# High and low activations of the MLP's first product in one matmul of 512 columns

**Profile.** The page is one execution under the profiler, slowest core; times in us unless marked ns, Lnnn a source line. Parts: engine busy times, 40 slices in busy tenths (PEclk is TensorE's granted clock), DMA queues, the critical chain, the costliest instruction groups (busy, mean ns, idle before and its releaser), DMA issues.

```text
span 642.6 us, 9093 instructions
## 1 busy us (share of the span) xinstructions
PE 617.6 (96%) x3391; PEld 515.0 (80%) x3391; DVE 474.3 (74%) x660; ACT 341.8 (53%) x581; POOL 39.5 (6%) x65
## 2 busy tenths in 40 slices
PE   3699999999999999999999999999999999999997
PEld 2367875677889989998977788788789899899985
DVE  4638998898778978889897898766786555455455
ACT  3437632658654354445458688666954453444440
POOL 3030011000000101010100000000000000000000
PEclk9699999999999999999999999999999999999999
DMA  8999599678488998999982665344476555556501
GB/s 287 387 356 395 180 318 384 224 247 277 156 284 316 376 366 306 351 363 337 360 320 82 246 197 196 133 126 155 132 267 225 171 182 188 191 196 196 196 0 65
DMA packets 59084, 156.43 MB, mean 243 GB/s; under 512 B 2818, under 2 KB 3312, under 8 KB 59056
## 3 DMA queue, kind: packets, MB, share of 16 engines
q1 hardware_dynamic: 47296, 112.41, 49.9%
q0 software_dynamic: 11760, 43.67, 19.2%
HBM read 155.02 MB, written 1.05 MB: 243 GB/s over the span
## 4 chain that ended last, share of the span: by engine, by line
PE 82%; DVE 10%; DMA 3%; issue 2%; ACT 2%; SPq 0%; DVEq 0%; ACTq 0%
PE ps L503 14%; PE ps L504 14%; PE ps L505 14%; PE ps L700 7%; PE ps L699 7%; PE ps L698 7%; PE ps L510 4%; PE ps L511 3%; PE ps L512 3%; DMA arena<-in_ada_w_dram 3%; DVE w_lo L1433 1%; DVE spare L1433 1%; DVE ada_acc L1450 1%; PE ps L607 1%; PE ps L622 1%
## 5 line engine op out<-in xcount | busy, mean ns | idle before, releaser
L1051 ACT ACTIVATE w_hi<-w_raw 128x1024 fp32r<-128x1024 f32 x180 | 189.2, 1058 | 205.0 <-PE ps L505 107.0
L1433 DVE TENSOR_TENSOR w_lo<-w_raw,w_hi 128x1024 fp32r<-128x1024 f32 x180 | 217.9, 1222 | 94.5 <-ACT w_hi L1051 94.3
L699 PE MATMUL ps<-a_lo,w_hi 128*128 128x256 f32 x384 | 108.7, 283 | 0.0
L700 PE MATMUL ps<-a_hi,w_lo 128*128 128x256 f32 x384 | 108.7, 283 | 0.0
L698 PE MATMUL ps<-a_hi,w_hi 128*128 128x256 f32 x384 | 108.6, 283 | 0.0
L503 PE MATMUL ps<-w_hi,m_hi 128*128 128x512 f32 x256 | 100.4, 392 | 0.0
L504 PE MATMUL ps<-w_lo,m_hi 128*128 128x512 f32 x256 | 99.8, 390 | 0.0
L505 PE MATMUL ps<-w_hi,m_lo 128*128 128x512 f32 x256 | 99.7, 389 | 0.0
L503 PE MATMUL ps<-w_hi,a_hi 128*128 128x512 f32 x224 | 92.7, 414 | 5.1 <-DVE a_lo L1587 5.1
L504 PE MATMUL ps<-w_lo,a_hi 128*128 128x512 f32 x224 | 88.3, 394 | 0.0
L505 PE MATMUL ps<-w_hi,a_lo 128*128 128x512 f32 x224 | 88.3, 394 | 0.0
(11 more groups left out here) (202 smaller groups left out, 708.9 us busy)
## 6 DMA issues: line engine op xcount, KB each, us to landing
w_raw<-in_mlp_w_dram SPq DMA_DIRECT2D x64, 1024.0 KB, 5.5
ada_raw<-in_ada_w_dram POOLq DMA_DIRECT2D x40, 1024.0 KB, 6.7
w_raw<-in_gla_w_in_dram SPq DMA_DIRECT2D x12, 1024.0 KB, 14.7
w_raw<-in_moba_w_in_dram SPq DMA_DIRECT2D x12, 1024.0 KB, 7.3
ada_raw<-in_ada_w_dram SPq DMA_DIRECT2D x4, 1024.0 KB, 13.2
arena<-in_ada_w_dram SPq DMA_DIRECT2D x4, 1024.0 KB, 14.3
w_raw<-in_gla_w_out_dram SPq DMA_DIRECT2D x4, 1024.0 KB, 9.3
w_raw<-in_moba_w_out_dram SPq DMA_DIRECT2D x4, 1024.0 KB, 5.0
```

The lines of the kernel that those rows point to most:

```text
L699: mm(o, w_hi[:, u, w], a_lo[:, a, :], start=False, stop=False)
L700: z = mm(o, w_lo[:, u, w], a_hi[:, a, :], start=False, stop=u == 3 and k == 1)
L1051: A(dst, w_raw[:, c // 2, c % 2], ACT.Copy).then_inc(hi_made, 1)
L1433: V.tensor_tensor(out, w_raw[:, c // 2, c % 2], w.bitcast(F32), ALU.subtract).then_inc(lo_made, 1)
```

**Timings so far.**

| | before |
|---|---|
| median of 3 runs | 643.22 us (643.02 to 643.33) |
| span of the profiled execution | 642.6 us |
| TensorE busy | 617.6 us, 96% |
| TensorE's weight loads busy | 515.0 us, 80% |
| VectorE busy | 474.3 us, 74% |
| ScalarE busy | 341.8 us, 53% |
| GpSimd busy | 39.5 us, 6% |
| DMA, mean over the span | 243 GB/s |

**Task.**

```python
def sq_relu_mlp(h, w1, w2):
    return jnp.square(jax.nn.relu(h @ w1)) @ w2
...
        x = x + g1 * y
        h = rms_norm(x, norm_mlp_g[i]) * (1 + sc2) + sh2
        x = x + g2 * sq_relu_mlp(h, mlp_w1[i], mlp_w2[i])
```

**Modification.** The high and low activations now lie side by side in one tile, a_both. In `up`, one matmul multiplies w_hi with both at once, 512 columns, and fills a whole bank: the first half is high x high, the second half low activations x high weights. The product with w_lo adds to the first half alone, as before. The two halves must then be added: ScalarE copies the second half from PSUM to SBUF (low_half), VectorE adds the first half to it and writes relu_c, and ScalarE applies relu in place in SBUF, where before it took relu straight from PSUM. The additions stand in VectorE's order after the fourth low weight of a step. TensorE waits for the sums, where it waited for the relus.

```diff
@@ -92,8 +92,8 @@
         ada_raw = sb("ada_raw", [P, 2, KC // 2, COLS])
         ada_acc = sb("ada_acc", [P, ADA_ACC, COLS])
         x = sb("x", [P, TB, D])
-        a_hi = sb("a_hi", [P, KC, SEQ], F32R)
-        a_lo = sb("a_lo", [P, KC, SEQ], F32R)
+        a_both = sb("a_both", [P, KC, 2, SEQ], F32R)
+        a_hi, a_lo = a_both[:, :, 0], a_both[:, :, 1]
         m_hi = sb("m_hi", [P, HC, SEQ], F32R)
         m_lo = sb("m_lo", [P, HC, SEQ], F32R)
         gates = sb("gates", [P, 2, D])
@@ -143,6 +143,7 @@
         relu = area(4 * K1, TB, COLS)
         relu_c = area(4 * K1, HC, SEQ)
         relu_2 = area(2 * K1, TB, COLS)
+        low_half = area(2 * K1, HC, SEQ)
         sq = area(5 * K1, HC, SEQ)
 
         g_v = area(0, TB, D)
@@ -225,6 +226,7 @@
         mod_p, mod_row_ok = sem("mod_p"), sem("mod_row_ok")
         gate_p, gate_ok = sem("gate_p"), sem("gate_ok")
         sc_arg, sc_ok = sem("sc_arg"), sem("sc_ok")
+        sum_ok, half_ok = sem("sum_ok"), sem("half_ok")
         x_new = sem("x_new")
         ms_ok = sem("ms_ok")
         ss_ok, ln_ok, r0_ok, xn_ok = sem("ss_ok"), sem("ln_ok"), sem("r0_ok"), sem("xn_ok")
@@ -294,6 +296,10 @@
         def in_bank(n, tb):
             return 4 + 2 * (n % 2) + tb
 
+        def sums_before(l):
+
+            return 1 + l * 2 * (NJ - 2)
+
         def y_bank(mlp, half, tb):
             return 4 + 2 * tb + half if mlp else 2 * half + tb
 
@@ -695,9 +701,9 @@
                             o = ps[:, c, 0:SEQ]
                             for k in range(2):
                                 w, a = slice(k * COLS + c * P, k * COLS + (c + 1) * P), 2 * u + k
-                                mm(o, w_hi[:, u, w], a_hi[:, a, :], start=u == 0 and k == 0, stop=False)
-                                mm(o, w_hi[:, u, w], a_lo[:, a, :], start=False, stop=False)
-                                z = mm(o, w_lo[:, u, w], a_hi[:, a, :], start=False, stop=u == 3 and k == 1)
+                                mm(ps[:, c, :], w_hi[:, u, w], a_both[:, a], start=u == 0 and k == 0, stop=u == 3 and k == 1)
+                                z = mm(o, w_lo[:, u, w], a_hi[:, a, :], start=False, stop=u == 3 and k == 1,
+                                       skip_group_check=True)
                         z.then_inc(unit_used, 1)
 
                 def down(u0, j, first, side={}):
@@ -720,13 +726,14 @@
                 pe.wait_ge(sq_ok, 2 * m0 + 2)
                 down(base + 8, 0, True, {0: lambda: turn(1)})
                 pe.wait_ge(sq_ok, 2 * m0 + 4)
+                pe.wait_ge(relu_ok, 2 * m0 + 4)
                 with pe.Fori(1, NJ - 1) as j:
-                    pe.wait_ge(relu_ok, 2 * j + 2 * m0 + 2)
+                    pe.wait_ge(sum_ok, 2 * j + sums_before(l) - 2)
                     up(8 * j + base + 4)
                     down(8 * j + base + 8, j, False)
 
                 j, u0 = NJ - 1, base + 4 * (2 * NJ - 1)
-                pe.wait_ge(relu_ok, 2 * (m0 + j) + 2)
+                pe.wait_ge(sum_ok, sums_before(l) + 2 * (NJ - 2))
                 for i in range(2):
                     fin_gate(12 * l + 10 + i, i)
                 if l + 1 < DEPTH:
@@ -1355,9 +1362,11 @@
                 def hidden(j, u_done):
 
                     act.wait_ge(unit_used, u_done)
-                    act.wait_ge(sq_ok, 2 * (m0 + j))
                     for b in range(2):
-                        A(relu_c[:, 2 * b:2 * b + 2], ps[:, 2 * b:2 * b + 2, 0:SEQ], ACT.Relu).then_inc(relu_ok, 1)
+                        A(low_half[:, 2 * b:2 * b + 2], ps[:, 2 * b:2 * b + 2, SEQ:2 * SEQ], ACT.Copy).then_inc(half_ok, 1)
+                    for b in range(2):
+                        act.wait_ge(sum_ok, 2 * j + sums_before(l) + b - 3)
+                        A(relu_c[:, 2 * b:2 * b + 2], relu_c[:, 2 * b:2 * b + 2], ACT.Relu).then_inc(relu_ok, 1)
                     for b in range(2):
                         act.wait_ge(relu_ok, 2 * (m0 + j) + b + 1)
                         squares_of(j, b, relu_c[:, 2 * b:2 * b + 2])
@@ -1872,11 +1881,21 @@
                         V.tensor_tensor(m_lo[:, 2 * b:2 * b + 2], sq[:, 2 * b:2 * b + 2],
                                         m_hi[:, 2 * b:2 * b + 2].bitcast(F32), ALU.subtract).then_inc(m_ok, 1)
 
+                def sums(j):
+
+                    dve.wait_ge(sq_ok, 2 * (m0 + j))
+                    for b in range(2):
+                        c = slice(2 * b, 2 * b + 2)
+                        dve.wait_ge(half_ok, 2 * j + l * 2 * (NJ - 2) + b - 3)
+                        V.tensor_tensor(relu_c[:, c], ps[:, c, 0:SEQ], low_half[:, c], ALU.add).then_inc(sum_ok, 1)
+
                 def step(u0, j, first=False, more=True, adas=()):
                     for c in range(8 if more else 4):
                         lo(u0 + c, c)
                         if c == 1:
                             hidden(j, u0 - 4, first)
+                        if c == 3 and not first:
+                            sums(j + 1)
                         if c in adas:
                             ada()
 
@@ -1959,6 +1978,7 @@
 
             V.memset(eps[:, :], EPS)
             V.memset(ones[:, :], 1.0).then_inc(set_up, 1)
+            V.memset(m_lo[:, 0, 0:1].bitcast(F32), 0.0).then_inc(sum_ok, 1)
             link(V.memset(sel[:, :], 0.0))
             for k in range(4):
                 z = V.memset(sel[32 * k:32 * k + 1, :], 1.0)
```

**Outcome.** The kernel now needs 0.89% more time.

| | before | changed |
|---|---|---|
| median | 643.28 us (643.02 to 643.59, 4 runs) | 649.14 us (648.37 to 650.06, 4 runs) |
| span of the profiled execution | 642.6 us | 646.6 us |
| TensorE busy | 617.6 us | 617.0 us |
| VectorE busy | 474.3 us | 487.2 us |
| ScalarE busy | 341.8 us | 354.4 us |

The changed kernel is slower: 1.0089 of the time before, 95% interval 1.0075 to 1.0103.

The account below looks back on a forecast made before the run. The prediction took TensorE to bound the kernel in both MLP loops and summed 643.2 - 4.9 (merged matmuls) + 0.8 (first-layer delays) = 639.1 us, range 637.8 to 641.3.

Parts of the forecast that it names:

- TensorE bounds both loops, so its issue time is what counts.: Both MLP loops: TensorE is busy 40.00 us in 40 us stretches, at granted clock 1.00, so its issue time is counted.
- One matmul of 512 columns for two of 256 saves 0.013 us a pair, 4.9 us in all: Up blocks: 2 x 0.12 = 0.240 us replaced by 0.227 us, for 384 pairs of weight and activation blocks.
- What is added (copies, additions) lies beside the path, and costs some 0.8 us in the first layer.: ScalarE copies about 1.06 us, VectorE additions about 1.3 us a pass; possible first-layer delay of low weight or m_lo, 0.8 us.
- VectorE had some 3.3 us to spare a pass on average: First layer: VectorE busy 34.16 us in 40, leaving some 3.3 us of a pass of 22.6 us.
- the sums and squares were due only at the next up block: Second layer: sums made by about 574, relus and squares by 576.5, next up block starting at 580.96 us.
- The strongest way to slower: First layer's six passes: additions push m_lo behind the down block's start, TensorE waits 1.3 us each, 646.1 us; slower 0.05.

**Why the prediction was wrong.**

It forecast 639.1 us, and 649.14 us were measured, on the other side of the 643.28 us before. Its steps, one by one:

- **TensorE bounds both loops, so its issue time is what counts.** Right for the kernel before, but for 0.3 us, and for the second layer's loop, which went from 134.52 to 133.40 us. In the first layer's loop it no longer held after the change: TensorE stood still for m_lo (the low part of the hidden values) in three passes.
- **One matmul of 512 columns for two of 256 saves 0.013 us a pair, 4.9 us in all** (384 x 0.013 is 5.0, a slip of no weight). Right in kind, mis-sized. The 0.227 us of a 512-column matmul was read in a row of equals; beside a 256-column one the pair takes 11.29 / 32 = 0.353 us, not 0.347, so 0.007 us are saved a pair, and the down block behind it got 0.03 us longer. That makes 0.19 us a pass, 2.3 us over twelve. With the additions and copies left out the kernel took 641.24 us, 2 us less than before; with the two matmuls of 512 columns first and the two of 256 behind them the pair took 11.14 / 32 = 0.348 us in one execution, close to the forecast.
- **The Trainium skill, "TensorE: Matmul & The Clock Gate", section "Back-to-back issue gap"**, gives columns over 2.4 GHz and 2.5 ns as the isolated gap of one matmul when the clock is up, and says that in a stream this is too much at large widths. By the formula the merge would save 0.0025 us a pair, as an estimate 1 us in all. The trace doesn't agree with either: 0.120 us for 256 columns are 13 ns above the columns' time, 0.227 us for 512 are 14 ns above.
- **What is added (copies, additions) lies beside the path, and costs some 0.8 us in the first layer.** This is the step that failed: in place of 0.8 us, the first layer's loop took 6.9 us more than with the exchange out of the way (140.30 against 133.40 us). It was argued from totals: VectorE had some 3.3 us to spare a pass on average, and the sums and squares were due only at the next up block. It overlooked that in ScalarE's order the fifth high weight of the pass stands behind the relus, which now wait for VectorE's additions, while VectorE's next task needs just that weight. In the pass looked at, the pause there went from 0.83 to 2.69 us, which with the 1.28 us of additions makes 3.1 us. In the passes with four pairs of modulation products there was no such slack. Ahead of the first of them VectorE had two pauses of 1.71 us in all between one m_lo (200.53 us) and the next (222.96 us) before the change, enough for the additions; after it, that one pause alone was 2.69 us. So m_lo came late and TensorE waited 0.4, 1.9 and 2.1 us. After the longest stand, 2.38 us between two matmuls, the granted clock fell from 1.00 to 0.50 within about 1 us of the resumption, and the down block took 12.66 us instead of 10.94.
- **The strongest way to slower: six waits of 1.3 us, because the additions push m_lo, 646.1 us.** The right place and the right sign, but three waits of 4.4 us in all, and the wrong cause. The additions alone don't do it: with one instruction of ScalarE moved, the rounding of the fifth weight put between the copies and the relus, the kernel has the same additions and no wait for m_lo, and it took 641.93 us, 0.9987 of the time before (0.9970 to 1.0003). That interval includes 1: even without the waits, the change as a whole is not clearly a gain.

The main cause of the outcome is therefore the exchange between ScalarE and VectorE, each waiting for the other in turn within an order that puts an unrelated weight behind the wait. Moving that one weight takes the changed kernel from 649.14 to 641.93 us, or from 1.0089 to 0.9987 of the kernel before as measured beside each; leaving the weight behind the relus and taking away the wait (relu straight from PSUM and ahead of the copies, additions and copies still made, their result unused) gives 641.27 us. The first layer's loop was 140.30 us in the changed kernel and 133.40 us with the weight moved; of these 6.9 us, 5.0 are longer up blocks, in which TensorE waits for m_lo, and 1.9 longer down blocks, 1.7 of them the one at the lower clock. The Trainium skill says in "TensorE: Matmul & The Clock Gate", section "Architectural detail: the array is 16× 32×32, not 1× 128×128", that ScalarE and VectorE are strict FIFO; the traces agree, since the rounding began at 254.86 us behind the relus and at 248.49 us when it stood before them.

What stays open: the stretch between the loops, which is 0.65 to 0.95 us longer in the three kernels that make the additions (165.42 to 165.72 us against 164.77), and unchanged with them left out; no run separates what makes VectorE's normalized values late there. And the fall of the clock was seen in one execution alone.

**What to carry to other kernels.**

When a change adds a step on another engine to a chain, look at what stands behind the new wait in each engine's order, not at the idle time in the total: slack is lost twice when one engine waits for another and the other's next task sits behind that wait. Work that does not depend on the awaited result goes ahead of the wait. And a saving of some nanoseconds for each of hundreds of matmuls should be read from a place with the same sequence of shapes.

**What the hardware showed that was not expected.**

- Matmuls of 512 and 256 columns in turn took 0.353 us a pair, in twos (512, 512, 256, 256) 0.348 us in one execution; in a row of equals one of 512 took 0.227 and one of 256 took 0.120.
- A stand of 2.38 us between two matmuls was followed by a granted clock of 0.50 from about 319 to 322 us, and 1.7 us were lost in the down block there; a stand of 2.16 us at 269 us in the same execution was followed by no fall of the clock.
